# Sums for the second norm made beside the products, and modulation units moved into the first norm chain of a conv FFN

### What does this kernel compute?

```python
def rmsnorm(x, g):
    xf = x.astype(jnp.float32)
    y = xf * lax.rsqrt(jnp.mean(xf * xf, axis=-1, keepdims=True) + EPS)
    return (y * g.astype(jnp.float32)).astype(x.dtype)

def modulate(h, shift, scale):
    return h * (1 + scale) + shift

def conv_ffn(h, w_up, conv_w, conv_b, w_down, grid):
    gate, up = jnp.split(h @ w_up, 2, axis=-1)
    gate = dwconv_grid(gate, conv_w, conv_b, grid)
    return (jax.nn.gelu(gate, approximate=True) * up) @ w_down

# what one boundary between two stages computes:
#   p  = the stage's product            (D = 1024 by 512 tokens, or 256 at the last boundary)
#   Y  = p * gate * norm_g
#   r1 = rsqrt(mean(p * p) + EPS)
#   X  = X + Y * r1
#   r2 = rsqrt(mean(X * X) + EPS)
#   H  = X * r2 * scale + shift         (the input of the next stage)
# with mean(X_new * X_new) * D = sum(X*X) + 2 * r1 * sum(X*Y) + r1 * r1 * sum(Y*Y)
```

### What was edited?

A class Ahead makes, on VectorE beside the stage's products, X*Y and Y*Y of each tile and their sums over the first seven tiles. TensorE sums those over the partitions, and the second mean square is worked out from the three sums with the formula above, in short operations on a few columns. `sums_of_x` is the place where sum(X*X) is carried on. The spread of r2 goes to another PSUM bank, so both spreads can stand at the same time, and VectorE does the change of X and the scaling of H tile by tile in one loop. In the first conv FFN eight of the 24 modulation units come first in the stream: three within the norm chain on TensorE, five between the steps of the first products, which now go over two outputs at once. In the RWKV projections the first eight outputs go over all eight at once, the negation of H moves from VectorE to ScalarE, and shift and mix of a tile follow directly on its scaling. The order of the weights in HBM follows.

```diff
--- before.py
+++ after.py
@@ -183,10 +183,10 @@
         return 16 * ((self.unit + u) // RING + 1)
-def weave(units, more):
-
-
-    order, v = [], 0
+def weave(units, more, early=0):
+
+
+    order, v = [(1, i) for i in range(early)], early
     for u in range(units):
         order.append((0, u))
         while v + 2 <= min(more, more * (u + 1) // (units - 2 if units > 2 * KD else units)):
...
@@ -594,6 +594,65 @@
+class Ahead(Beside):
+
+
+    SUMS = 7
+
+    def __init__(self, k, cols, sq, total, xy, yy):
+        super().__init__(k, cols, sq, total)
+        n = cols.stop - cols.start
+        self.cols, self.n = cols, n
+        self.crossed, self.cross_sums = k.shared("crossed", 4), k.shared("cross_sums", 1)
+        self.xy, self.yy = [x[:, 0:n] for x in xy], [x[:, 0:n] for x in yy]
+        self.first_cross = True
+
+    def cross(self, dve, link, o, Y):
+        y = Y[:, o, 0:self.n]
+        at = 2 if o == 0 else o % 2
+        for t, x in ((self.xy, self.k.X[:, o, self.cols]), (self.yy, y)):
+            ins = dve.tensor_tensor(t[at], x, y, ALU.mult)
+            if o == KD - 1:
+                ins.then_inc(self.crossed.sem, 1)
+            else:
+                link.mark(ins)
+        if 1 <= o < KD - 1:
+            link.wait()
+            for t in (self.xy, self.yy):
+                ins = dve.tensor_tensor(t[2], t[2], t[at], ALU.add)
+                if o == KD - 2:
+                    ins.then_inc(self.crossed.sem, 1)
+                else:
+                    link.mark(ins)
+        if o < KD - 2:
+            link.wait()
+
+    def cross_up(self, pe, x, at):
+        for n, b in enumerate(self.blocks):
+            mm = pe.matmul(self.k.ps[:, self.SUMS, at + b:at + b + 1], lhsT=x[:, n * P:(n + 1) * P], rhs=self.k.ones[:, 0:1],
+                           start=self.first_cross, stop=True, skip_group_check=True)
+            self.first_cross = False
+        return mm
+
+    def add_totals(self, pe):
+        pe.wait_ge(self.added.sem, self.added.at(KD - 2))
+        self.add_up(pe, self.total, self.blocks)
+        pe.wait_ge(self.crossed.sem, self.crossed.at(2))
+        self.cross_up(pe, self.xy[2], 0)
+        self.cross_up(pe, self.yy[2], NB)
+
+    def add_last(self, pe, fill=lambda n: None):
+        fill(1)
+        pe.wait_ge(self.squares.sem, self.squares.at(KD))
+        self.add_up(pe, self.sq[1], self.blocks).then_inc(self.sums.sem, 1)
+        fill(1)
+        pe.wait_ge(self.crossed.sem, self.crossed.at(3))
+        self.cross_up(pe, self.xy[1], 0)
+        pe.wait_ge(self.crossed.sem, self.crossed.at(4))
+        self.cross_up(pe, self.yy[1], NB).then_inc(self.cross_sums.sem, 1)
+
+
+
 class Norm:
@@ -629,49 +688,90 @@
 class AfterY(Norm):
-
-    def __init__(self, k, cols, scale, shift, before, sq, Y):
-        super().__init__(k, cols, scale, shift, Rms(k, "after", range(cols.start // P, cols.stop // P), 404))
+    PARTS, BY_POOL, OWN = (0, 1, 3, 2, 5, 4, 7, 6), (3, 5, 7), (0, 1, 2, 4, 6)
+
+    def __init__(self, k, cols, scale, shift, before, Y):
+        super().__init__(k, cols, scale, shift, Rms(k, "after", range(cols.start // P, cols.stop // P), 404, squares=0))
+        self.rms.SPREAD = 7
         self.before, self.Y, self.n = before, Y, cols.stop - cols.start
-        self.sq = [x[:, 0:self.n] for x in sq]
-        self.part, self.changed, self.summed = k.shared("part", KD), k.shared("changed", KD // 2), k.shared("summed", KD - 1)
-        self.odd = k.shared("odd_changed", KD // 2)
-
-    def tensor(self, pe):
-        self.before.add_tiles(pe)
+        self.part, self.changed, self.odd = k.shared("part", KD), k.shared("changed", KD - 3), k.shared("odd_changed", 3)
+        self.sums_of_x, self.tail = k.sm[:, 408:412], k.sm[:, 412:416]
+
+    def tensor(self, pe, fill=lambda n: None):
+        self.before.add_last(pe, fill)
+        fill(1)
         self.before.to_all(pe)
-        for i in range(KD):
-            pe.wait_ge(self.rms.squares.sem, self.rms.squares.at(i + 1))
-            mm = self.rms.add_up(pe, self.sq[i % 2], self.rms.blocks)
-            mm.then_inc(self.rms.sums.sem if i == KD - 1 else self.summed.sem, 1)
         self.rms.to_all(pe)
-    def vector(self, dve):
-        k, cols, Y = self.k, self.cols, self.Y
-        self.before.invert(dve)
-        for i in range(KD + 1):
-            if i < KD:
-                dve.tensor_tensor(Y[:, i, 0:self.n], Y[:, i, 0:self.n], k.ps[:, Rms.SPREAD, cols], ALU.mult).then_inc(self.part.sem, 1)
-            if i % 2:
-                dve.wait_ge(self.part.sem, self.part.at(i))
-                dve.tensor_tensor(k.X[:, i - 1, cols], k.X[:, i - 1, cols], Y[:, i - 1, 0:self.n], ALU.add).then_inc(self.changed.sem, 1)
-        super().vector(dve)
+    def vector(self, dve, then=lambda i: None, later=0):
+        k, cols, Y, before, rms = self.k, self.cols, self.Y, self.before, self.rms
+        own = rms.own
+        link = Link(k.dvel, dve)
+        before.cross(dve, link, KD - 1, Y)
+        dve.wait_ge(before.sums.sem, before.sums.at(1))
+        dve.tensor_scalar(before.r[:, own], k.ps[:, Rms.COLUMNS, own], 1.0 / D, EPS, ALU.mult, ALU.add).then_inc(before.mean.sem, 1)
+        dve.wait_ge(before.root.sem, before.root.at(1))
+        dve.reciprocal(before.r[:, own], before.r[:, own]).then_inc(before.inverse.sem, 1)
+        dve.wait_ge(before.inverse.sem, before.inverse.at(1))
+        dve.wait_ge(before.cross_sums.sem, before.cross_sums.at(1))
+        x, tail, r = self.sums_of_x[:, own], self.tail[:, own], before.r[:, own]
+        both = k.ps[:, Ahead.SUMS, 0:2 * NB].rearrange("p (s b) -> p s b", s=2)
+        link(dve.tensor_tensor(tail, both[:, 1, own], r, ALU.mult))
+        link(dve.scalar_tensor_tensor(tail, both[:, 0, own], 2.0, tail, ALU.mult, ALU.add))
+        link(dve.tensor_tensor(tail, tail, r, ALU.mult))
+        link(dve.tensor_tensor(x, x, tail, ALU.add))
+        dve.tensor_scalar(rms.r[:, own], x, 1.0 / D, EPS, ALU.mult, ALU.add).then_inc(rms.mean.sem, 1)
+        dve.wait_ge(rms.root.sem, rms.root.at(1))
+        dve.reciprocal(rms.r[:, own], rms.r[:, own]).then_inc(rms.inverse.sem, 1)
+        dve.wait_ge(before.spread.sem, before.spread.at(1))
+
+        def part(i):
+            dve.tensor_tensor(Y[:, i, 0:self.n], Y[:, i, 0:self.n], k.ps[:, Rms.SPREAD, cols], ALU.mult).then_inc(self.part.sem, 1)
+
+        def change(i):
+            dve.wait_ge(self.part.sem, self.part.at(self.PARTS.index(i) + 1))
+            dve.tensor_tensor(k.X[:, i, cols], k.X[:, i, cols], Y[:, i, 0:self.n], ALU.add).then_inc(self.changed.sem, 1)
+
+        def scaled(i):
+            if i in self.BY_POOL:
+                dve.wait_ge(self.odd.sem, self.odd.at(self.BY_POOL.index(i) + 1))
+            else:
+                dve.wait_ge(self.changed.sem, self.changed.at(self.OWN.index(i) + 1))
+            dve.tensor_tensor(k.H[:, i, cols], k.X[:, i, cols], k.ps[:, rms.SPREAD, cols], ALU.mult).then_inc(self.normed.sem, 1)
+            then(i)
+
+        for i in (0, 1):
+            part(i)
+            change(i)
+            if i == 0:
+                dve.wait_ge(rms.spread.sem, rms.spread.at(1))
+            scaled(i)
+        for i in (2, 4, 6):
+            part(i + 1)
+            part(i)
+            change(i)
+            scaled(i)
+            scaled(i + 1)
+        for i in range(KD, KD + later):
+            then(i)
+        link.close()
     def pool(self, pool):
         k, cols = self.k, self.cols
-        for i in range(1, KD, 2):
-            pool.wait_ge(self.part.sem, self.part.at(i + 1))
+        for i in self.BY_POOL:
+            pool.wait_ge(self.part.sem, self.part.at(self.PARTS.index(i) + 1))
             pool.tensor_tensor(k.X[:, i, cols], k.X[:, i, cols], self.Y[:, i, 0:self.n], ALU.add).then_inc(self.odd.sem, 1)
-    def scalar(self, act):
+    def scalar(self, act, then=lambda i: None):
+        k = self.k
         self.before.take_root(act)
+        self.rms.take_root(act)
         for i in range(KD):
-            done = self.odd if i % 2 else self.changed
-            act.wait_ge(done.sem, done.at(i // 2 + 1))
-            if i >= 2:
-                act.wait_ge(self.summed.sem, self.summed.at(i - 1))
-            act.activation(self.sq[i % 2], self.k.X[:, i, self.cols], ACT.Square).then_inc(self.rms.squares.sem, 1)
-        super().scalar(act)
+            act.wait_ge(self.normed.sem, self.normed.at(i + 1))
+            for h, c in self.halves:
+                ins = act.activation(k.H[:, i, c], k.H[:, i, c], ACT.Identity, scale=self.scale(i, h), bias=self.shift(i, h))
+            ins.then_inc(self.h.sem, 1)
+            then(i)
@@ -2051,10 +2151,16 @@
                 if o >= 4:
                     pe.wait_ge(k.act.sem, k.act.at(o - 3))
             gemm(k, pe, 8, KD, lambda kk: k.H[:, kk, cols], lambda o: k.ps[:, o % 4, 0:n], before, signals)
+            rms.add_totals(pe)
         @block.vector
         def _(dve):
             gate.vector(dve)
+            link = Link(k.dvel, dve)
```

(93 more changed lines are left out.)

### What does the profiler show before the change?

How to read it: one execution, slowest core, us unless ns; L and a number is a source line. 1 busy time by engine, 2 the same in 40 slices (tenths; PEclk the granted TensorE clock), 3 DMA queues, 4 the chain that set the end, 5 groups by cost and what they waited for, 6 DMA issues and landing times. The chain is left out here.

```text
span 3326.8 us, 54854 instructions
## 1 busy us (share of the span) xinstructions
PE 3102.2 (93%) x24374; PEld 1905.5 (57%) x24374; DVE 1033.2 (31%) x2267; ACT 587.9 (18%) x1333; POOL 230.6 (7%) x205
## 2 busy tenths in 40 slices
PE   7999998999999999899888999999897888888998
PEld 5899884533333333446664444444645687777887
DVE  4365105211101110240451433400404555651650
ACT  1011113200000000220342100000203434432100
POOL 0000000000000000000221000000001231220000
PEclk8999999899999999899898999999798999897999
DMA  9755549499988899520003133333111000004340
GB/s 378 301 187 218 181 171 421 165 383 391 390 347 361 359 386 398 240 76 26 3 1 139 76 127 139 127 126 126 57 38 48 25 15 14 14 3 191 128 151 13
DMA packets 88494, 577.07 MB, mean 173 GB/s; under 512 B 9536, under 2 KB 15936, under 8 KB 20672
## 3 DMA queue, kind: packets, MB, share of 16 engines
q1 hardware_dynamic: 84800, 568.27, 43.8%
q10 hardware_dynamic: 3456, 5.24, 0.4%
HBM read 567.19 MB, written 6.29 MB: 172 GB/s over the span
## 5 line engine op out<-in xcount | busy, mean ns | idle before, releaser
L272 PE MATMUL ps<-H,ring 128*128 128x256 f32 (+1 forms) x2480 | 805.0, 487 | 12.3 <-ACT H L621 7.0
L272 PEld LDWEIGHTS ps<-H,ring 128*128 128x128 f32 x2480 | 478.2, 194 | 335.5 <-issue 298.1
L272 PE MATMUL ps<-W,ring 128*128 128x256 f32 (+1 forms) x1616 | 497.1, 469 | 13.4 <-DVE W L3020 8.0
L1865 PE MATMUL ps<-ring,W 128*32 128x512 f32 (+1 forms) x2816 | 461.4, 594 | 1.7 <-ACT H L1924 1.7
L272 PEld LDWEIGHTS ps<-W,ring 128*128 128x128 f32 x1616 | 309.3, 193 | 200.8 <-issue 170.5
L1865 PEld LDWEIGHTS ps<-ring,W 128*32 128x32 f32 (+1 forms) x2816 | 142.5, 123 | 306.7 <-issue 304.1
L1888 PE MATMUL ps<-ring,W 128*64 128x512 f32 (+1 forms) x1408 | 231.1, 594 | 0.0
L2146 DVE SCALAR_TENSOR_TENSOR W<-ps,vec,W 128x189 f32<-128x189 f32 (+3 forms) x396 | 173.3, 438 | 14.0
L3545 POOL TENSOR_TENSOR ring<-ring 128x512 f32<-128x512 f32 x96 | 124.5, 1313 | 526.2 <-DVE ring L3569 458.8
L1888 PEld LDWEIGHTS ps<-ring,W 128*64 128x64 f32 (+1 forms) x1408 | 70.9, 123 | 156.9 <-issue 156.9
L306 PE MATMUL ps<-ring,spread 128*32 128x512 f32 x768 | 101.1, 634 | 23.3 <-DMA ring<-weights 18.8
(11 more groups left out here) (447 smaller groups left out, 3138.6 us busy)
## 6 DMA issues: line engine op xcount, KB each, us to landing
ring<-weights SPq DMA_DIRECT2D x528, 1024.0 KB, 7.9
rkv<-W ACTq DMA_DIRECT2D x16, 256.0 KB, 2.0
ring<-rkv SPq DMA_DIRECT2D x8, 512.0 KB, 3.6
X<-tokens SPq DMA_DIRECT2D x2, 1024.0 KB, 8.9
ring<-rw_tiles SPq DMA_DIRECT2D x8, 256.0 KB, 2.6
rkv<-W ACTq DMA_DIRECT2D x8, 128.0 KB, 2.3
ring<-rkv SPq DMA_DIRECT2D x8, 128.0 KB, 3.7
out<-X SPq DMA_DIRECT2D x8, 128.0 KB, 1.9
```

The costliest lines, as they stand in the source:

```text
L272: mm = pe.matmul(out(o), lhsT=k.ring[:, k.slot(at), p * P:(p + 1) * P], rhs=rhs(kk), start=kk == 0 and not (shared_bank and o % 2), stop=k ...
L1865: mm = pe.matmul(ps[at:at + n, r, :], lhsT=moe.Hg[:, kt, FIRST * e + first:FIRST * e + first + n], rhs=w[e][:, kk * WIDE:(kk + 1) * WIDE], ...
```

### What were the times without the change?

| | |
|---|---|
| median of three runs | 3330.53 us (3325.06 to 3331.04) |
| profiled execution | 3328.68 us, span 3326.8 us |
| TensorE busy | 3102.2 us, 93% of the span |
| VectorE / ScalarE / GpSimd busy | 1033.2 / 587.9 / 230.6 us |
| mean granted TensorE clock | 0.952 of full |
| HBM read | 567.19 MB, 172 GB/s over the span |

### What happened to the run time?

The edit saved 1.5% of the run time.

The kernel took 3276.81 us (median of four runs, 3274.25 to 3281.26), against 3329.82 us before (four runs, 3325.06 to 3331.04): a ratio of 0.9845, 95% interval 0.9828 to 0.9862, which is 46 to 57 us less.

A forecast was written before the change was run, and what follows sets the result against it. The prediction took TensorE to be what the span waits for. Gains of 18, 20 and 6 us summed to 44 us, less 3 us for unseen waits: likeliest 3289.5 us, range 3279 to 3302.

The forecast's parts named there:

- the deduction of 3 us: Whole kernel: 3 us taken off the 44 us sum of gains, for waits the prediction did not see.
- the path between the stages: Between stages: TensorE has nothing useful to do; at the first conv FFN products end at 1811.7 us, next begin at 1839.5.
- The RWKV term: RWKV projections: first eight outputs end at 2368 to 2371 us instead of 2390.9; gain 20 us.
- The term of the second conv FFN: Second conv FFN: no units to fill in; 7.0 us of sums vanish, 1 us of cross sums comes; gain 6 us.
- The first conv FFN: First conv FFN boundary: 1871.8 us in all before, about 1853 to 1855 after; gain 18 us (14 to 21).
- The price of a modulation unit: First conv FFN: the eight moved units cost 15.4 us elsewhere, at 1.93 us each.
- the three units inside the chain: First conv FFN: three modulation units fill the short chain after 3 us of sums, before the product steps.
- The strongest way to the other side: Units keep half clock through first boundary, VectorE feeds eight outputs too slowly, barriers and cross sums eat the rest: 3338 us.

### Why the prediction came out too high

The gain was forecast at 41 us, and the medians lie 53 us apart, 46 to 57 us by the interval of the ratio. The forecast was a sum of three terms, 18 us at the first conv FFN, 20 us at the RWKV projections and 6 us at the second conv FFN, less 3 us for waits that it did not see. In the traces the three places gave 16.7, 22.9 and 8.4 us, 48.0 together. The 7 us between 41 and 48.0 are the steps that failed: the deduction of 3 us, 2.9 us at the RWKV projections and 2.4 us at the second conv FFN, against 1.3 us too much at the first. The other 5 us lie outside the three places: the profiled execution after the change took 3281.26 us, inside the stated range of 3279 to 3302, and was the slowest of four whose median is 3276.81. That the path between the stages was the right place was forecast rightly; what the moved modulation units do there was not.

**Main cause of the gain, which was forecast rightly.** One-column sums of squares of the changed X stood in the chain between two stages, 13.8 us of them at half clock with 512 tokens; sums made by VectorE beside the products replaced them. The first product of the RWKV projections came 16.2 us after the stage before instead of 33.4, and that of the first conv FFN after 13.4 us instead of 27.8 (without units in the chain). But the sums, with the loop that now changes and scales X tile by tile, are only half of it: with all orders of products as before they made the kernel 26.2 us faster. New orders without the new sums made it 8.0 us faster, and the sums and orders together, without the moved units, 51.2 us. The difference is made where both meet. At the eight first RWKV outputs the sums alone brought 5.2 us, the order alone 4.8, both 22.9: an early start brings tiles one at a time, and only outputs that all take each tile as it comes turn that into time.

**The blanket deduction of 3 us for unseen waits failed.** No row stood behind it, and nothing was found for it. Without it the sum was 44 us against 48.0.

**The RWKV term was too small: 20 us forecast, 22.9 measured.** The forecast added 14.6 us of chain, 27.6 us of products and 3 us for a low clock, 45.2 us, and the stretch took 45.5. That is a gain of 23 us, but it wrote the end as 2368 to 2371 us, from 2390.9, and put the low end of that gain, 20 us, into the sum. That its 45.2 us came true is in part luck: the clock cost 1.8 us and not 3 (eight outputs took 29.4 us against 27.6 at full clock), and the start came after 16.2 us and not 14.6. The last cross sums (of X*Y and Y*Y) ran at half clock there, 3.55 us for sixteen instructions that took 1.93 at full clock; that this is what the start was late by is likely and not shown, as the forecast does not split its 14.6 us.

**The term of the second conv FFN was too small: 6 us forecast, 8.4 measured, and 10.1 to 10.2 in two other profiles of the same code.** It took 7.0 us of vanished sums less 1 us of cross sums. The first product came 7.0 us after the stage before instead of 15.8, 8.7 us sooner: with the sums went also the 1.6 us in which TensorE had waited for the first squared tile. The forecast also left out that these products now go over two outputs at once; with one output after the other the stretch still gained 7.5 us.

**The first conv FFN was nearly right, 18 forecast and 16.7 measured, by errors that cancel, which is luck.** The price of a modulation unit was read from a row with sixteen instructions and 1.93 us. Those were two units; one is eight instructions and 0.97 us, or 1.06 us when it stands alone in a row. Both the 15.4 us that were to be saved elsewhere and the 9.6 us for five units between the first products were about twice too large. The forecast had the first two outputs end 41 to 43 us after the stage before, and the first of them was taken after 35.5. The forecast also took it that the three units inside the chain fill time of TensorE that would be lost, and this step of its mechanism failed. The kernel with all units in their old places took 3275.25 us, no more than the full change's 3276.81: the first output came 6.4 us earlier without them, for 7.8 us of units that were done later. In the chain TensorE is itself on the path, with sums and spreads, so what stands between them delays them, and at half clock two of the three took 1.93 us each.

**The strongest way to the other side, a clock kept at half by the units and a VectorE too slow for eight outputs, did half happen.** The clock did fall to 0.50 in the chain although TensorE was busy in 5.00 of 5.00 us with sums and units, but it had risen before the first product (1.00 from 1829.5 us on, the product at 1831.7), so that only sums, units and spreads paid. It fell to 0.50 in the kernel with no units in the chain as well, so the fall is not shown to be the work of the units. The second half did not happen: the eight RWKV outputs ran 29.4 us without a wait.

**The base moves as well.** The stretch from the ninth RWKV output through the scan to the second square stage, where the change adds only VectorE work beside products and other waits for four outputs, took 666.3 to 674.3 us in six profiles, and the kernel before had the longest. A forecast of 41 us off 3330.5 leaves no room for that; the range's low end at 3279 was 51 us below, and the interval of the ratio runs from 46 to 57.

What stays open: why that stretch differs by up to 8 us between executions, and with it the 5 us by which the medians lie further apart than the three places account for. Its granted clock in eighths of the scan ran from 0.78 to 0.97 in different patterns, but no run varied the clock alone.

### What carries over to other kernels?

When a chain between two stages is shortened, ask at once at what rate its results then arrive and whether the next stage can use each one fully: shortening and reordering were worth 5 us each at one boundary and 23 together. Filling a chain with other work of the same engine only helps in time in which that engine truly waits; here it moved 7.8 us of work and hid at most 1.8 of it. Before a row prices a unit of work, count its instructions against the code, and don't take off a round sum for waits that no row shows.

### What did the hardware show that was not expected?

The same sixteen one-column instructions took 1.93 us while the granted clock was 1.00 and 3.57 us at 0.50, so matmuls with one column pay nearly the full factor, 1.85; their weight loads fill that time:

```profile
1820.80 3.49 PEld L632 LDWEIGHTS ps<-const,W 128*128 128x128 f32 x16 [1.66 <-issue]
1820.81 3.57 PE L632 MATMUL ps<-const,W 128*128 128x1 f32 x16
```

The trace showed TensorE busy for 10 us on end (1818 to 1828), with sums, spreads and units that write 32 output rows each, and the granted clock fell from 1.00 to 0.50 in that time; it rose again at about 1829, at the end of the spreads and before the last unit ahead of the products. Where the units were back in their old places it fell to 0.50 too, and rose at 1828.0, while the first products ran. The Trainium skill, "TensorE: Matmul & The Clock Gate", section "What's actually happening", says that the clock has two states, 1.2 and 2.4 GHz, and that activity releases the throttle. The two levels agree with the trace (0.50 and 1.00), and a busy row of TensorE alone did not tell here which of them was granted.
